# Recurrent scan: products by chunk of 64 rows or columns, three state buffers, and the second state update ahead of X3

## The chip, the cores and the metric

The kernel runs on one core of one Trainium2 chip. The metric is the device time of one execution in microseconds (us). TensorE (PE) multiplies, VectorE (DVE) and ScalarE (ACT) move and combine what it leaves in PSUM, GpSimd (POOL) does small copies and stores, and SyncE (SP) issues the loads.

## The reference

One layer of a hybrid encoder over 1024 tokens. Only its RWKV-7 scan is touched: for 2 directions and 8 heads of 64 channels, a state `S` of 64x64 is carried over the 1024 tokens.

```python
def step(S, inp):
    r_t, w_t, k_t, v_t, a_t, b_t = inp
    sa = jnp.einsum('dbhvk,dbhk->dbhv', S, a_t)
    S = S * w_t[..., None, :] + sa[..., None] * b_t[..., None, :] + v_t[..., None] * k_t[..., None, :]
    y = jnp.einsum('dbhvk,dbhk->dbhv', S, r_t)
    return S, y
S0 = jnp.zeros((2, B, H, N, N), jnp.float32)
_, ys = lax.scan(step, S0, xs)
```

Before the scan the layer projects its input, after it come a differential attention, the output projection, a mixture of 32 experts and a gate.

## The kernel before

`rwkv_scan` works in units. A unit is one tile of 128 channels (two heads, 64 rows each) and 128 tokens (two chunks of 64) for both directions; there are 4 x 8 = 32 units, and they are run as a first body, a loop of 15 passes with two bodies each, and two last bodies. Everything is float32.

A body does three things for different units at once, interleaved by hand in each engine's program:

- *front* of unit i: the inverse of a triangular matrix of each head, chunk and direction by repeated squaring. The helper `each` issues eight 64x64 products a step (four blocks, by two chunks: rows 0 to 63 and rows 64 to 127), `turned` the same with an identity. The steps d1 to x5 (`FP`, `FA`, `FV`) alternate: PE makes a product in a PSUM bank, ACT copies it (`copied`) or DVE adds it to X (`added`: x1, x2, x3, x4, x5), and PE goes on.
- *rest* of unit i-1: PE applies the inverse to the inputs (`xa,X`, bank pb6), ACT copies the result to `ua`; PE makes the transition matrices (`mt`, bank pb7), DVE masks them by head, POOL adds the identity (`mt1`); PE makes `yr` in pb5, ACT copies it to `ya`, PE transposes a half of it and DVE adds r (`rt`). Then `state(7, 0)` makes the state after the first chunk (three accumulating products for each direction: `ua`, `vt`, `mt1`), DVE scales it and masks it by head (`moved("mid", ...)`), `state(5, 1)` makes the second one, and `moved("end", ...)` carries it to the next unit. The output y is four products of `rt` with the states.
- *more*, for unit i+1: PE transposes the loaded operands (L428), ACT copies them (`ta`, `tv`, `b0`, `b1`), and `chunk_matrix` makes four matrices (`kj0`, `kj1`, `bj0`, `bj1`), which DVE masks with `causal`.

Products that belong to one chunk or one head use all 128 rows of the array: the other half of the operand is zero. ACT writes `bk` once for each chunk with the rows of the other chunk scaled to zero (L257), SP loads `byhead` with the rows of one head beside zeros that POOL wrote once, and `rt` has one tile for each direction and chunk, with zero columns for the other chunk. PE's order is the program's; every step waits with `wait_ge` on the count of another engine's steps (`Steps`, `Line`), and each DVE and ACT step also waits for the step before it on its own engine. There are two state buffers for each direction, `st[d][0]` and `st[d][1]`, and y reads both, so `end`, which overwrites the first, stands behind y on DVE.

SP issues ten loads for each unit: for each direction `opt`, two for `byhead`, `vc` and `ended`. ACT issues the zeroing of the experts' output, 2 MB a pass.

Of the kernel before, what the change touches and what calls it, by code (L numbers as in the profile page):

```python
# [15 lines left out]
P = 128  # L16
# [59 lines left out]
def rwkv_scan(nc, k, ops, vals, end_decay, y, yb):  # L76
# [4 lines left out]
    with ExitStack() as ctx:  # L81
# [4 lines left out]
        byhead = [[sb(f"byhead{s}{d}", [P, 4, P]) for d in dirs] for s in slots]  # L86
# [6 lines left out]
        bk = [sb(f"bk{s}", [P, 2, 2, 2, P]) for s in slots]  # L93
# [13 lines left out]
        rt = [[sb(f"rt{d}{c}", [P, P]) for c in range(2)] for d in dirs]  # L107
        st = [[sb(f"st{d}{n}", [P, P]) for n in range(2)] for d in dirs]
# [8 lines left out]
        zeroed, cleared, passed = sem("zeroed"), sem("cleared"), sem("s_passed")  # L117
# [7 lines left out]
        SA = Steps("ta0 tv0 b00 b01 ta1 tv1 b10 b11")  # L125
        SV = Steps("kj0 kj1 bj0 bj1 e0")
        SP = Steps("tm0 tm1 kj0 kj1 bj0 bj1")
# [4 lines left out]
        RV = Steps("mt rt00 rt01 rt10 rt11 mid0 mid1 y0 y1 end0 end1")  # L132
        RP = Steps("ua mt yr rt mid0 mid1 end0 end1 y0 y1")
        by_unit = lambda ps, d: ps[:, d * 2 * P:(d + 1) * 2 * P].rearrange("p (h k e) -> p h k e", h=2, k=2)
        quad = lambda ps: ps[:].rearrange("p (u n) -> p u n", u=4)
        blocks = lambda ps: ps[:, 0:4 * CHUNK].rearrange("p (u n) -> p u n", u=4)
        of_chunk = [slice(c * CHUNK, (c + 1) * CHUNK) for c in range(2)]
# [16 lines left out]
        def _(sp):  # L154
            with sp.Fori(0, RW_TILES) as c:
                with sp.Fori(0, PAIRS // 2) as j:
                    for s in slots:
# [5 lines left out]
                        for d in dirs:  # L163
# [3 lines left out]
                            for h in range(2):  # L167
                                rows = slice(h * HEAD, (h + 1) * HEAD)
                                sp.dma_start(byhead[s][d][rows, 2 * h:2 * h + 2, :],
                                             row(ops[d, h * HEAD:], chan, HEAD)[:, 0:2, tok]).then_inc(loaded[s], 16)  # L170
# [5 lines left out]
        def _(pool):  # L176
# [7 lines left out]
            for s in slots:  # L184
                for d in dirs:
                    pool.memset(byhead[s][d][:], 0.0)
            for d in dirs:
                for c in range(2):
                    last = pool.memset(rt[d][c][:], 0.0)
            last.then_inc(zeroed, 1)  # L190
            pool.wait_ge(zeroed, 1)
            for s in slots:
                pool.sem_inc(slot_free[s], 1)
            pool.sem_inc(yo_free, 2)

            def front(s, i, nth):

                pool.wait_ge(loaded[s], nth * 160 + 160)
# [6 lines left out]
                pool.wait_ge(start_pe, SP("bj1", i))  # L205
# [4 lines left out]
            def store(s, i, c, j, nth):  # L210
                pool.wait_ge(rest_dve, RV("mt", i))
                pool.tensor_tensor(mt1[:], mt[:].rearrange("p d c n -> p (d c) n"), four(k.ident[:]), ALU.add
                                   ).then_inc(mt1_made, 1)
                pool.wait_ge(rest_dve, RV("end1", i))
# [29 lines left out]
        def _(act):  # L244
# [4 lines left out]
            def transposes(d, s, i):  # L249
# [6 lines left out]
                for c in range(2):  # L256
                    line(f"b{d}{c}", nc.scalar.activation(bk[s][:, d, c, :, :], ps[:, 1:3, :], ACT.Copy,  # L257
                                                          scale=k.chunk_col[:, c:c + 1]))
# [55 lines left out]
        def _(dve):  # L314
# [3 lines left out]
            def chunk_matrix(at, s, i):  # L318
                line = Line(dve, start_dve, SV, i)
                line.at = at  # L320
                nm, t, n, d = (("kj0", kj, 6, 0), ("kj1", kj, 4, 1), ("bj0", bj, 2, 0), ("bj1", bj, 7, 1))[at]
                dve.wait_ge(start_pe, SP(nm, i))
                line(nm, masked(t[s][:, d, :, :], blocks(pb[n]), causal[:, d, :, :]))
# [9 lines left out]
            def body(s, i, front, rest, more):  # L333
# [7 lines left out]
                def moved(name, ps, n):  # L341

                    for d in dirs:
                        c = n if d == 0 else 1 - n
                        after(f"{name}{d}", nc.vector.scalar_tensor_tensor(
                            out=st[d][1 - n][:], in0=ps[:, d * P:(d + 1) * P], scalar=end_kept[r][:, d, c:c + 1],
                            in1=k.head_ones[:], op0=ALU.mult, op1=ALU.mult))
# [5 lines left out]
                if rest:  # L353
                    dve.wait_ge(rest_pe, RP("mt", i - 1))
                    after("mt", masked(mt[:].rearrange("p d c n -> p (d c) n"), quad(pb[7]), four(k.head_ones[:])))
# [3 lines left out]
                if rest:  # L359
                    dve.wait_ge(rest_pe, RP("rt", i - 1))  # L360
                    dve.wait_ge(kept, i)
                    for d in dirs:
                        for c in range(2):
                            cols = slice(c * CHUNK, (c + 1) * CHUNK)
                            after(f"rt{d}{c}", nc.vector.tensor_tensor(
                                rt[d][c][:, cols], pb[6][:, d * P + c * CHUNK:d * P + (c + 1) * CHUNK],
                                r_kept[r][:, d, cols], ALU.add))
                if rest:
                    dve.wait_ge(rest_pe, RP("mid1", i - 1))
                    moved("mid", pb[7], 0)  # L370
                if front:
                    added("x2", X2, pb[2], X1)
                if front:
                    added("x3", X3, pb[0], X2)
                if rest:

                    dve.wait_ge(rest_pe, RP("y1", i - 1))
                    dve.wait_ge(rest_act, RA("ya1", i - 1))
                    dve.wait_ge(yo_free, i)
                    for d in dirs:  # L380
                        after(f"y{d}", nc.vector.tensor_tensor(
                            yo[r][:, d, :], pb[6][:, d * P:(d + 1) * P],
                            ya[:, d, 0, :, :].rearrange("p h e -> p (h e)"), ALU.add))
                    moved("end", pb[5], 1)
# [15 lines left out]
        def _(pe):  # L400
# [30 lines left out]
            def chunk_matrix(at, s):  # L431
                ps, n, d = ((6, 3, 0), (4, 3, 1), (2, 2, 0), (7, 2, 1))[at]
                for c in of_chunk:
                    last = mm(blocks(pb[ps])[c], opt[s][d][:, n, c], byhead[s][d][:, :, c])
                sp(last)

            def body(s, i, front, rest, more):
# [8 lines left out]
                def state(ps, n):  # L446

# [2399 lines left out]
```

## Time and profile before

| | us |
|---|---|
| median of 3 runs | 3371.9 (3370.13 to 3376.21) |
| profiled execution, its own time | 3371.77 |
| profiled execution, first to last instruction | 3370.3 |
| scan, first loads to last store of y | 428.7 to 1105.8 |
| mean granted TensorE clock | 0.948 of full speed |

The scan is about a fifth of the span. The profile comes from one execution: a timeline row gives start, length, engine, line, operation and tiles, and in brackets the idle time of the engine before it and what ended that. A float32 product appears as two MATMUL records, so "x16" is eight products. Product ends are modelled; the distance from one row's start to the next row's start is what a step costs.

### The profile page before, as it was taken

The page shows a single profiled execution, that of the slowest core. Times are in us where ns is not written, and L with a number is a line of the kernel's source. Part 1 is how long each engine was busy: PE and PEld are TensorE (multiplying, and loading weights), DVE is VectorE, ACT ScalarE, POOL GpSimd, SP SyncE. Part 2 cuts the span into 40 slices and gives each one's busy share as a digit, 9 for nine tenths or more (in the row PEclk, how much of TensorE's full clock was granted, in tenths as well). Part 3 has the DMA queues.
Part 4 walks back from the last instruction along what each step waited for, and adds up shares of the span by engine and source line. Part 5 has one row for each costly group of instructions (what it writes and reads, how often), then busy time and mean ns, then how long its engine had stood idle before and what let it go on. Part 6 is the DMA issues. An engine that isn't in the chain of part 4 may idle for free. (4 is left out here: it accounts for less than half of the span.)

```text
span 3370.3 us, 63467 instructions
## 1 busy us (share of the span) xinstructions
PE 3034.6 (90%) x23034; PEld 2132.6 (63%) x23035; DVE 1906.5 (57%) x2699; ACT 1325.7 (39%) x1853; POOL 449.9 (13%) x606
## 2 busy tenths in 40 slices
PE   6999979999999688593999999999989999999968
PEld 4877758888887565482454554554546666666646
DVE  4578634444444477684464654554656666666665
ACT  3343334434443477451433332334334444444421
POOL 2324111111211000012010000100100000000030
PEclk8999989999999799796999999999999999999989
DMA  4233423333333210355677576576778999999964
GB/s 163 66 126 115 187 86 117 112 105 100 101 103 138 93 45 7 115 136 138 224 252 255 213 255 216 198 261 226 253 256 289 334 336 337 335 337 336 336 262 144
DMA packets 388520, 649.57 MB, mean 193 GB/s; under 512 B 44140, under 2 KB 140088, under 8 KB 387384
## 3 DMA queue, kind: packets, MB, share of 16 engines
q1 hardware_dynamic: 341480, 531.80, 45.3%
q10 hardware_dynamic: 21536, 65.02, 5.6%
q0 software_dynamic: 25424, 51.70, 4.8%
q8 instruction: 49, 0.80, 0.1%
q14 instruction: 31, 0.25, 0.0%
HBM read 539.05 MB, written 109.33 MB: 192 GB/s over the span
## 5 line engine op out<-in xcount | busy, mean ns | idle before, releaser
L1655 DVE TENSOR_TENSOR wrest<-wslot,whigh 128x2048 fp32r<-128x2048 f32 x264 | 586.7, 2283 | 10.7 <-ACT whigh L1572 10.0
L1572 ACT CAST whigh<-wslot 128x2048 fp32r<-128x2048 f32 x264 | 483.7, 1900 | 1.4 <-issue 1.4
L1874 PE MATMUL hc<-wslot,aTt 128*128 128x512 f32 x1024 | 455.9, 598 | 0.0
L1874 PEld LDWEIGHTS hc<-wslot,aTt 128*128 128x128 f32 x1024 | 186.8, 190 | 233.1 <-issue 212.6
L1822 PE MATMUL hc<-whigh,xparts 128*128 128x512 f32 x544 | 223.7, 411 | 0.0
L270 ACT COPY N<-pb 128x256 f32<-128x256 f32 x288 | 107.3, 373 | 278.1 <-PE pb L401 258.4
L1823 PE MATMUL hc<-wrest,xparts 128*128 128x512 f32 x544 | 216.5, 398 | 0.0
L1824 PE MATMUL hc<-whigh,xparts 128*128 128x512 f32 x544 | 216.3, 398 | 0.0
L1576 ACT ACTIVATE sig<-glu 128x512 f32<-128x512 f32 (+1 forms) x80 | 50.6, 632 | 400.4 <-DVE glu L1667 340.7
L1830 PE MATMUL hc<-whigh,xparts 128*128 128x512 f32 x480 | 196.3, 409 | 0.0
L1831 PE MATMUL hc<-whigh,xparts 128*128 128x512 f32 x480 | 190.2, 396 | 0.0
L339 DVE TENSOR_TENSOR X<-pb,X 128x256 f32<-128x256 f32 x160 | 67.9, 425 | 207.6 <-PE pb L401 207.6
L2695 PE MATMUL zp<-u_high,winh 128*128 128x512 f32 x432 | 173.6, 402 | 10.1 <-DVE winr L2507 10.1
L1669 DVE TENSOR_SCALAR lin<-hc 128x512 f32<-128x512 f32 x64 | 44.3, 691 | 224.1 <-PE hc L1824 175.9
L2695 PE MATMUL zp<-u_high,winr 128*128 128x512 f32 x432 | 169.2, 392 | 0.0
L2695 PE MATMUL zp<-u_rest,winh 128*128 128x512 f32 x432 | 169.2, 392 | 0.0
L1581 ACT COPY aTt<-etp 128x512 f32<-128x512 f32 x64 | 37.5, 587 | 329.0 <-PE etp L1801 329.0
L1520 POOL DMA_DIRECT2D gidx<-row_token x49 | 27.9, 569 | 849.2 <-issue 849.2
L1835 PE MATMUL hc<-wrest,xparts 128*128 128x512 f32 x480 | 125.9, 399 | 1.7
L1822 PEld LDWEIGHTS hc<-whigh,xparts 128*128 128x128 f32 x544 | 103.0, 189 | 37.7 <-issue 15.6
L1824 PEld LDWEIGHTS hc<-whigh,xparts 128*128 128x128 f32 x544 | 103.0, 189 | 25.0
L1823 PEld LDWEIGHTS hc<-wrest,xparts 128*128 128x128 f32 x544 | 103.2, 190 | 22.0
(416 smaller groups left out, 5940.8 us busy)
## 6 DMA issues: line engine op xcount, KB each, us to landing
wslot<-in_w SPq DMA_DIRECT2D x192, 2048.0 KB
expert_out<-zeros ACTq DMA_DIRECT2D x15, 2048.0 KB, 7.6
scan_ops<-res SPq DMA_DIRECT2D x8, 2048.0 KB, 9.6
opt<-scan_ops SPq DMA_DIRECT2D x64, 256.0 KB, 3.2
expert_out<-yo ACTq DMA_DIRECT2D x64, 256.0 KB, 7.2
win<-in_w_in SPq DMA_DIRECT2D x27, 512.0 KB, 4.1
byhead<-scan_ops SPq DMA_DIRECT2D x128, 64.0 KB, 2.8
wslot<-in_w_ple_gate SPq DMA_DIRECT2D x4, 2048.0 KB
```

Of the source, the lines that this page charges most:

```text
L270: line(name, nc.scalar.copy(out[:], blocks(ps)))
L339: line(name, nc.vector.tensor_tensor(out[:], blocks(ps), x[:], ALU.add))
L1572: nc.scalar.copy(part_of(w_high[c], h), part_of(w[c], h)).then_inc(high_made, 1)
L1655: nc.vector.tensor_tensor(part_of(w_rest[c], h), part_of(w[c], h), part_of(w_high[c], h), ALU.subtract).then_inc(rest_made, 1)
L1822: nc.tensor.matmul(hc[c][:], x[:, HIGH, q, :], w_high[c][:, q, :], start=False, stop=False)
L1823: nc.tensor.matmul(hc[c][:], x[:, HIGH, q, :], w_rest[c][:, q, :], start=False, stop=False)
L1824: last = nc.tensor.matmul(hc[c][:], x[:, REST, q, :], w_high[c][:, q, :], start=False, stop=(q == ND - 1))
L1830: nc.tensor.matmul(hc[c][:], x[:, HIGH, q, :], w_high[c][:, q, :], start=False, stop=False)
L1831: nc.tensor.matmul(hc[c][:], x[:, REST, q, :], w_high[c][:, q, :], start=False, stop=False)
L1835: last = nc.tensor.matmul(hc[c][:], x[:, HIGH, q, :], w_rest[c][:, q, :], start=False, stop=(q == ND - 1))
L1874: return nc.tensor.matmul(hc[c][:], aT[:, q, :], w[c][:, q, :], start=False, stop=(q == ND - 1))
L2695: last = nc.tensor.matmul(zp[q % 2][:, half], a[s][:, kt, :], b[:, kt, half], start=(kt == 0 and n == 0), stop=(kt == ND - 1 and n == 2))
```

## The change

Products of one chunk or one head take only the 64 rows, or write only the 64 columns, that they need:

- `byhead` and its loads go; `chunk_matrices` makes, for each direction, chunk and head, one product of 64 rows, 64 columns and 128 moving columns. Heads go to different banks, chunks to different output rows. Two steps of eight products (`kj` to pb6 and pb4, `bj` to pb2 and pb7) stand for four of two. Both `kj` masks of DVE now wait for the one step, both `bj` masks for the other.
- `bk` is copied once, without a scale. `mt` is four products of 64 rows with 128 moving columns, to pb7 and pb6, instead of two of 128 rows with 256, and DVE masks it in two steps.
- In `state` the `ua` and `vt` products take the 64 rows of the chunk. The two directions have different rows and different banks. The `mt1` products stay at 128 rows.
- `rt` is one tile, made by one DVE step instead of four; y is four products with 64 output rows each, and is added to `ya` by one DVE step instead of two.
- With three state buffers a direction, `end` no longer overwrites what y reads. DVE does it ahead of x3, and PE waits for it ahead of the step that uses bank pb1.
- POOL's eight memsets at the start of the scan go, and the count of loads is 96 instead of 160.

```diff
-                for c in range(2):
-                    line(f"b{d}{c}", nc.scalar.activation(bk[s][:, d, c, :, :], ps[:, 1:3, :], ACT.Copy,
-                                                          scale=k.chunk_col[:, c:c + 1]))
+                line(f"b{d}", nc.scalar.copy(bk[s][:, d, :, :], ps[:, 1:3, :]))
...
+        at_step = lambda s: (2 * s, 1, 2 - 2 * s)
+        state_at = lambda n, d: ((pb[7], pb[5]), (pb[5], pb[1]))[n][d][:, P * (n - n * d):P * (n - n * d) + P]
...
-            def chunk_matrix(at, s):
-                ps, n, d = ((6, 3, 0), (4, 3, 1), (2, 2, 0), (7, 2, 1))[at]
-                for c in of_chunk:
-                    last = mm(blocks(pb[ps])[c], opt[s][d][:, n, c], byhead[s][d][:, :, c])
+            def chunk_matrices(n, banks, s):
+                passed()
+                for d in dirs:
+                    for c in of_chunk:
+                        for h, ps in enumerate(banks):
+                            last = mm(by_dir(pb[ps])[c, d, :, :], opt[s][d][of_chunk[h], n, c],
+                                      opt[s][d][of_chunk[h], 0:2, c])
                 sp(last)
...
-                def state(ps, n):
-
+                def state(n):
+                    chunk = (n, 1 - n)
+                    passed()
                     for d in dirs:
-                        c = n if d == 0 else 1 - n
-                        out = pb[ps][:, d * P:(d + 1) * P]
-                        mm(out, bk[r][:, d, c, 0, :], flat(ua[:, d, 0, :, :]), True, False)
-                        mm(out, bk[r][:, d, c, 1, :], vt[r][:, d, :], False, False)
-                        rp(mm(out, mt1[:, 2 * d + c, :], st[d][n][:], False, True))
+                        c = of_chunk[chunk[d]]
+                        mm(state_at(n, d), bk[r][c, d, 0, :], flat(ua[c, d, 0, :, :]), True, False)
+                    for d in dirs:
+                        c = of_chunk[chunk[d]]
+                        mm(state_at(n, d), bk[r][c, d, 1, :], vt[r][c, d, :], False, False)
+                    for d in dirs:
+                        rp(mm(state_at(n, d), mt1[:, 2 * d + chunk[d], :], st[d][at_step(r)[n]][:], False, True))
...
+                    passed()
                     for d in dirs:
-                        last = mm(pb[7][:, d * 2 * P:(d + 1) * 2 * P], flat(ua[:, d, 1, :, :]), bk[r][:, d, :, 0, :])
+                        for n, c in enumerate(of_chunk):
+                            last = mm(pb[7 - n][:, d * P:(d + 1) * P], flat(ua[c, d, 1, :, :]), bk[r][c, d, 0, :])
                     rp(last)
...
                 if rest:
+                    passed()
                     for d in dirs:
-                        out = pb[6][:, d * P:(d + 1) * P]
-                        mm(out, rt[d][d][:], st[d][0][:], True, False)
-                        rp(mm(out, rt[d][1 - d][:], st[d][1][:], False, True))
+                        for n, c in enumerate(of_chunk):
+                            last = mm(pb[6][c, d * P:(d + 1) * P], rt[:, d, c], st[d][at_step(r)[n if d == 0 else 1 - n]][:])
+                    rp(last)
                 if front:
                     fv("x3")
+                    if rest:
+                        rv("end1")
                     fp(each(1, of(N1), of(X3)))
...
-                    chunk_matrix(0, 1 - s)
+                    chunk_matrices(3, (6, 4), 1 - s)
                 if front:
                     fa("t4")
                     fp(each(1, of(T4), of(Z2)))
                 if more:
-                    chunk_matrix(1, 1 - s)
-                    chunk_matrix(2, 1 - s)
-                    pe.wait_ge(start_act, SA("b01", i + 1))
-                    chunk_matrix(3, 1 - s)
+                    pe.wait_ge(start_act, SA("b0", i + 1))
+                    chunk_matrices(2, (2, 7), 1 - s)
```

On VectorE, in the first body of the loop, between the first scaled state and the output y (X_3 is the step x3, st the states, yo the output), the program before reads:

```order
L345 SCALAR_TENSOR_TENSOR st01<-pb7,end_kept0,head_ones 128x128
...
L339 TENSOR_TENSOR X_2<-pb2,X_1 128x256
...
L339 TENSOR_TENSOR X_3<-pb0,X_2 128x256
...
L381 TENSOR_TENSOR yo0<-pb6,ya 128x128
...
L345 SCALAR_TENSOR_TENSOR st00<-pb5,end_kept0,head_ones 128x128
...
L345 SCALAR_TENSOR_TENSOR st10<-pb5,end_kept0,head_ones 128x128
```

And the changed one, at the same place:

```order
L334 SCALAR_TENSOR_TENSOR st01<-pb7,end_kept0,head_ones 128x128
...
L328 TENSOR_TENSOR X_2<-pb2,X_1 128x256
...
L334 SCALAR_TENSOR_TENSOR st02<-pb5,end_kept0,head_ones 128x128
...
L334 SCALAR_TENSOR_TENSOR st12<-pb1,end_kept0,head_ones 128x128
...
L328 TENSOR_TENSOR X_3<-pb0,X_2 128x256
```

The two steps of `end` stand ahead of X_3 instead of behind y, and write the third buffer.

On TensorE, at the end of the same body, from the transposition of X_4 to the next unit's `xa` product (N_9 is the step x5's product), the program before reads:

```order
L401 MATMUL pb0<-ident_c,X_4 64x64 x8
L401 MATMUL pb6<-byhead00,opt00 64x256 x2
...
L401 MATMUL pb1<-N_9,N_11 64x64 x8
L401 MATMUL pb4<-byhead01,opt01 64x256 x2
L401 MATMUL pb2<-byhead00,opt00 64x256 x2
...
L401 MATMUL pb7<-byhead01,opt01 64x256 x2
...
L401 MATMUL pb6<-xa1,X_51 64x128 x8
```

And the changed one (of each eight products the first two are shown):

```order
L384 MATMUL pb0<-ident_c,X_4 64x64 x8
L384 MATMUL pb6<-opt00 64x128
L384 MATMUL pb4<-opt00 64x128
...
L384 MATMUL pb1<-N_9,N_11 64x64 x8
...
L384 MATMUL pb2<-opt00 64x128
L384 MATMUL pb7<-opt00 64x128
...
L384 MATMUL pb6<-xa1,X_51 64x128 x8
```

Behind the last 64x64 step of the inverse PE has eight products of 128 moving columns instead of six of 256.

## Rows read from the trace of the kernel before

**Rows 1.** Windows: busy us and records by engine, granted clock, DMA share, GB/s.

```profile
446.00:460.00 14.00, 12.29 (x264) 10.11 (x264) 4.24 (x10) 6.39 (x19) 0.37 (x1) 1.00 0.26 78
...
600.00:700.00 100.00, 97.60 (x1827) 83.52 (x1825) 44.94 (x119) 40.42 (x109) 19.30 (x40) 1.00 0.32 95
...
1096.00:1100.00 4.00, 2.79 (x14) 2.52 (x15) 0.87 (x3) 0.00 (x0) 0.00 (x0) 0.63 0.01 4
```

**Rows 2.** Tile mt on DVE, 600 to 900 us: lengths, first and last start.

```profile
L316 DVE TENSOR_TENSOR mt<-pb,head_ones x15: 690/690/694, 608.6 to 890.6; 128x512 f32<-128x512 f32 x15
```

**Rows 3.** Timeline of PE, parts of one unit: start, length, group.

```profile
704.01 0.68 PE L401 MATMUL pb<-N 64*64 64x64 f32 x16
704.62 1.51 PE L401 MATMUL pb<-byhead,opt 128*64 128x256 f32 x12
706.07 1.09 PE L401 MATMUL pb<-xa,X 64*64 64x128 f32 x16
706.99 0.67 PE L401 MATMUL pb<-ident_c,bj 64*64 64x64 f32 x16
708.11 1.12 PE L401 MATMUL pb<-bk,ua 128*128 128x256 f32 x4 [0.45 <-ACT ua L275]
709.16 0.68 PE L401 MATMUL pb<-N,X_e 64*64 64x64 f32 x16
...
713.26 0.39 PE L401 MATMUL pb<-ua,bk 128*128 128x128 f32 x2
...
714.69 0.68 PE L401 MATMUL pb<-N 64*64 64x64 f32 x16
...
715.77 0.49 PE L401 MATMUL pb<-ua,bk 128*128 128x128 f32 x2
716.10 0.39 PE L401 MATMUL pb<-vt,bk 128*128 128x128 f32 x2
716.32 0.39 PE L401 MATMUL pb<-st,mt 128*128 128x128 f32 x2
...
717.30 0.68 PE L401 MATMUL pb<-X,N 64*64 64x64 f32 x16
717.92 1.16 PE L401 MATMUL pb<-st,rt 128*128 128x128 f32 x8
719.00 0.68 PE L401 MATMUL pb<-X,N 64*64 64x64 f32 x16
```

**Rows 4.** Timeline of DVE, the same unit.

```profile
714.84 0.74 DVE L345 SCALAR_TENSOR_TENSOR st<-pb,end_kept,head_ones 128x128 f32<-128x128 f32 x2
...
718.03 0.42 DVE L339 TENSOR_TENSOR X<-pb,X 128x256 f32<-128x256 f32 x1 [1.72 <-PE pb L401]
```

**Rows 5.** Timeline of ACT, the same unit.

```profile
703.01 0.85 ACT L270 COPY N<-pb 128x256 f32<-128x256 f32 x2
...
707.20 0.78 ACT L275 COPY ua<-pb 128x256 f32<-128x256 f32 x2 [1.66 <-PE pb L401]
```

**Rows 6.** PE outside the scan: one timeline row, one group of instructions (busy, mean ns).

```profile
1200.96 1.99 PE L888 MATMUL sp<-kn,qn 64*128 64x512 f32 x8
```

```profile
L1850 PE MATMUL hc<-wslot,xtail 128*32 128x512 f32 x1024 | 115.0, 602 | 0.0
```

**Rows 7.** Timeline of all engines at the start of the scan.

```profile
425.88 1.92 POOL L186 MEMSET byhead<- 128x512 f32 x4
...
428.69 0.66 SPq L166 DMA_DIRECT2D opt<-scan_ops  x1
429.46 1.48 SPq L169 DMA_DIRECT2D byhead<-scan_ops  x2
...
437.32 0.87 PE L428 MATMUL pb<-ident,opt 128*128 128x128 f32 x3 [20.42 <-DMA ended<-end_decay]
```

**Rows 8.** Timeline of all engines at the end of the scan.

```profile
1096.32 0.46 PE L401 MATMUL pb<-ua,bk 128*128 128x128 f32 x2 [1.24 <-DVE rt L365]
...
1105.82 1.09 POOL L217 DMA_DIRECT2D scan_y<-yo  x2 [11.46 <-DVE st L345]
```

More of the change, by code:

```diff
@@ L92, in rwkv_scan @@
         vt = [sb(f"vt{s}", [P, 2, P]) for s in slots]
-        bk = [sb(f"bk{s}", [P, 2, 2, 2, P]) for s in slots]
+        bk = [sb(f"bk{s}", [P, 2, 2, P]) for s in slots]
         xa = [sb(f"xa{s}", [P, 2, 2, 2, HEAD]) for s in slots]
@@ L106, in rwkv_scan @@
         mt1 = sb("mt1", [P, 4, P])
-        rt = [[sb(f"rt{d}{c}", [P, P]) for c in range(2)] for d in dirs]
-        st = [[sb(f"st{d}{n}", [P, P]) for n in range(2)] for d in dirs]
+        rt = sb("rt", [P, 2, P])
+        st = [[sb(f"st{d}{n}", [P, P]) for n in range(3)] for d in dirs]
         pb = [ctx.enter_context(nc.psum_tensor(f"pb{n}", [P, HALF], F32)) for n in range(8)]
@@ L166, in _ @@
                             sp.dma_start(opt[s][d][:], src).then_inc(loaded[s], 16)
[L167 to L170, printed above, removed]
                             sp.dma_start(vc[s][d][:], row(vals, chan, P)[:, tok]).then_inc(loaded[s], 16)
@@ L354, in body @@
                     dve.wait_ge(rest_pe, RP("mt", i - 1))
-                    after("mt", masked(mt[:].rearrange("p d c n -> p (d c) n"), quad(pb[7]), four(k.head_ones[:])))
+                    for c in range(2):
+                        after(f"mt{c}", masked(mt[:, :, c, :], quad(pb[7 - c])[:, 0:2, :],
+                                               k.head_ones[:].unsqueeze(1).to_broadcast([P, 2, P])))
                 if front:
@@ L361, in body @@
                     dve.wait_ge(kept, i)
[L362 to L370, printed above, removed]
+                    after("rt", nc.vector.tensor_tensor(rt[:], quad(pb[6])[:, 0:2, :], r_kept[r][:], ALU.add))
+                    moved("mid", 0)
                 if front:
                     added("x2", X2, pb[2], X1)
+                if rest:
+                    moved("end", 1)
                 if front:
@@ L375, in body @@
                 if rest:
-                    dve.wait_ge(rest_pe, RP("y1", i - 1))
+                    dve.wait_ge(rest_pe, RP("y", i - 1))
                     dve.wait_ge(rest_act, RA("ya1", i - 1))
                     dve.wait_ge(yo_free, i)
[L380 to L384, printed above, removed]
+                    after("y", nc.vector.tensor_tensor(yo[r][:], quad(pb[6])[:, 0:2, :],
+                                                       ya[:, :, 0, :, :].rearrange("p d h e -> p d (h e)"), ALU.add))
                 if front:
@@ L497, in body @@
                     ra("ya1")
+                    rv("mt1")
                     for d in dirs:
@@ L501, in body @@
                     pe.wait_ge(mt1_made, i)
-                    if not front:
-                        rv("rt11")
-                    state(7, 0)
+                    state(0)
                 if front:
@@ L511, in body @@
                     rv("mid1")
-                    state(5, 1)
+                    state(1)
                 if front:
@@ L547, in body @@
                 if more:
-                    chunk_matrix(1, 1 - s)
-                    chunk_matrix(2, 1 - s)
-                    pe.wait_ge(start_act, SA("b01", i + 1))
-                    chunk_matrix(3, 1 - s)
+                    pe.wait_ge(start_act, SA("b0", i + 1))
+                    chunk_matrices(2, (2, 7), 1 - s)
             def start(s, i):
-                pe.wait_ge(loaded[s], 160)
+                pe.wait_ge(loaded[s], 96)
                 for d in dirs:
                     transposes(d, s)
-                for at in range(3):
-                    chunk_matrix(at, s)
-                pe.wait_ge(start_act, SA("b01", i))
-                chunk_matrix(3, s)
-            pe.wait_ge(zeroed, 1)
+                chunk_matrices(3, (6, 4), s)
+                pe.wait_ge(start_act, SA("b0", i))
+                chunk_matrices(2, (2, 7), s)
             pe.wait_ge(cleared, 2)
```

47 lines of the change are left out of this document (21 added, 26 removed).

## The prediction

> **What bounds the kernel now.** Only the scan changes, so I read the windows of the scan first: PE is busy 97.60 of 100 us, at a granted clock of 1.00, while DVE has 44.94 and ACT 40.42 [rows 1]. So a unit's period is PE's own list of steps, and PE time taken out of it comes off the kernel, until another engine's answer is late. The period comes from the 15 mt steps of DVE: 608.6 to 890.6 us are 14 periods, 20.14 us each [rows 2]. Then I walked one unit on PE's timeline [rows 3], from start to start, and beside each step looked at how late the DVE or ACT answer that it needs is [rows 4, 5]. The start and the end of the scan, where little overlaps, stand apart [rows 7, 8].
>
> Four prices serve throughout. A full product of 128 moving columns costs 0.22 us (716.10 to 716.32), so two of 256 columns are 0.89. A step of eight 64x64 products costs about 0.5 us; eight with 128 moving columns cost 0.92 (706.07 to 706.99) [rows 3]. An answer begins 0.21 us after PE's step ends (xa ends at 706.99, ACT starts at 707.20), and PE starts 0.13 us after an answer (707.98 to 708.11) [rows 3, 5]. Six products of 256 columns and 64 output columns take 1.45 us where three pairs side by side are 1.34 (three times 0.445), and mt takes 1.05 where two are 0.89 [rows 3]: about 0.1 us for each change between array shapes. The Trainium skill (TensorEngine Tiling (Array Packing), Tiling Modes, Key Properties) says that changing the tiling mode drains the engine; it speaks against a change that puts more shapes in a row. Without that price the sum below would be 12 us lower.
>
> **Do half-size products run side by side?** This decides most. Two kinds of pair are in the trace. Products of 64 rows and 128 columns, in different row halves: four of 512 moving columns took 1.99 us where full price is 16 times 0.22, 3.56 [rows 6]. So the mt products and the first two pairs of each state should cost half. Products with all rows and different output columns: 512 with four column positions took 115.0 us, 0.22 each instead of 0.89 [rows 6]. So y should cost half too. What no row shows is four 64x64 tiles at once, two of them sharing rows and two sharing columns, as in chunk_matrices; the steps of the inverse pair only (rows 0 to 63 with output 0 to 63, and the other two halves). The bounds are two at once, 0.92 us for eight (as xa), and four at once, 0.47. I take four, since rows and columns each overlap alone, and the banks of the two row halves differ. The Trainium skill (the same page, Available Configurations) lists 64x64 as four tiles; with it the sum is mine, with two at once 3306.
>
> **The steady unit, step by step.**
>
> *mt.* 1.05 us becomes two pairs, 0.45, and two changes of shape, 0.2: 0.40 saved. Its start does not move against xa: it waits for both ua copies (0.21 + 0.78 + 0.13 behind xa), as now. DVE's mask is two steps of 0.42 us instead of one of 0.69 and POOL's addition follows; that answer is now over a microsecond early for the first state, which has yr and three steps of the inverse ahead of it, so these cost nothing.
>
> *First state.* 1.43 us (713.26 to 714.69) becomes two pairs, two full products and three changes: 0.45 + 0.44 + 0.3 = 1.19. Saved 0.24. The next state still starts 1.08 us later: the two inverse steps between take that, and DVE's mid answer needs 0.21 + 0.74 + 0.13 from the end of the products [rows 3, 4]. The one DVE step for rt leaves this answer free of a queue.
>
> *Second state.* 1.53 us (715.77 to 717.30; its first product took 0.33 instead of 0.22, a wait for mid) becomes 1.19: 0.34 saved.
>
> *From there to the step N1 with X3.* Now 1.70 us (717.30 to 719.00): one inverse step of 0.62 and y, 1.08, and x3 is finished at 718.45, half a microsecond before PE goes on [rows 4]. With y halved PE would be there after 0.62 + 0.45 + 0.2. But DVE now does end first. Counted from the start of the inverse step, end starts at 0.11 (0.21 behind the products, which end 0.1 ahead of the next shape), ends at 0.85, x3 runs from 0.89 to 1.31, and PE goes on at 1.44. Saved 0.26, not 0.43: end ahead of x3 puts a wait of 0.17 us here. The inverse steps and both transposes behind it stand queued on PE. The new wait for end itself is covered by this one for x3.
>
> *The end of the unit.* The step T4 needs ACT's second copy, which ends at 703.86 [rows 5]; PE began at 704.01. The shorter first chunk step can't bring it forward (0.04 us at most), and PE waits some 0.2 us. Behind T4, DVE's x5 is next on the path: T4's 0.47, 0.21, 0.42, 0.13, so xa starts 1.23 us behind T4's start, with the second chunk step (0.5) hidden under that wait. It was 2.06 (704.01 to 706.07). Saved 0.83. With two tiles at once the first chunk step delays T4 by 0.2 and xa starts 1.39 behind it: saved 0.47.
> The transposition of bj behind xa stays bound by DVE's queue (x5 and three masks in a row), but is finished before ua.
>
> Sum: 0.40 + 0.24 + 0.34 + 0.26 + 0.83 + 0.04 = 2.1 us. The period goes to 18.0 us, 30 times: **63 us**.
>
> **Once only.** The start: POOL's memsets from 425.88 go, and the first load can be issued 2.5 us earlier than 428.69. Two byhead loads a direction take 1.48 us of SP's issue, with a gap like the 0.11 behind the first load for each, 3.4 for both directions [rows 7]. So 5.9 us earlier, and the chunk products of the first unit, alone on PE, another 0.8 by estimate (four steps of 0.45 become two of 0.47): 6.7. The first body has only the gain of its end, 0.8; the body behind the loop has all but that, 1.2. The last body has no front to hide anything: mt saves 0.4, the first state no longer waits for the four rt steps (1.24 us idle [rows 8]), and the shorter states and y and the order of end and y another 3 to 4. The clock falls there (0.63 at 1096 to 1100 [rows 1]) and will still. I take 5 of bounds 3 and 6.5. Together 13.7 us.
>
> ACT loses a scaled copy of each direction, SP and DMA the byhead loads; neither is waited for in the loop, so nothing comes of them.
>
> Total 76.7 us. The profiled execution took 3371.77, practically the median: **3295 us**.
>
> **The rivals.**
>
> *Two tiles at once* in the chunk steps. 2.1 becomes 1.75 a unit: 3306. For it: all 64x64 steps seen pair only. Against it: each kind of sharing overlaps by itself.
>
> *The row pairs don't overlap when they are short.* In the attention 512 moving columns follow each load of weights, here only 128. If the loads of the two row halves queue for each other, nothing of the overlap may be left: mt costs 0.89 + 0.2, and each state six full products and three changes, 1.64: instead of 0.98 these three lose 0.36. That leaves 0.76 a unit: 3336. Against it: eight 64x64 products with their loads fit into 0.5 us, so loads do overlap where both halves differ.
>
> *Answers later than counted.* DVE's masks take two blocks of 128 elements instead of one of 256, PE has more waits, and four gaps are now set by DVE. If each is 0.15 us worse: 0.6 a unit, 3314.
>
> *The clock falls, and the kernel is slower.* The new gaps (0.26 at xa, 0.5 ahead of the bj transposition, 0.1 at mt, 0.2 at T4, 0.2 at N1) leave PE 93% busy. If the granted clock went to 1.2 GHz in every unit, its gain would be gone from 4.2 us at the lower clock on, each such us costing half of one; at half of each 18 us it loses 4.5 and keeps none of 2.1: 30 times 2.4 more and 13.7 less, 3430. Against it: at 88% busy, in front-only work with gaps, the clock held at 1.00 [rows 1].
>
> *The states' bounds below:* if a change of shape inside them costs nothing, both save 0.2 more: 3283.
>
> **How the numbers follow.** Forecast, with four at once and shape changes between 0 and 0.1: 0.52. Two at once: 0.18. Later answers: 0.13. Row pairs serial: 0.11. Clock or a stall of unknown kind: 0.04, and another 0.02 for nothing measurable. The range 3279 to 3325 takes in the first three, a little more than 8 in 10 before their own tails, and leaves out the serial row pairs and what is worse. Only under 3365 is faster, and 0.2% (about 7 us) is what a measurement of this kernel can tell: faster 0.94, same 0.02, slower 0.04.
>
> **What would show it.** Period of mt on DVE 18.0 us; eight chunk products in about 0.5 us (0.9 would be two at once); a state from first product to the next step 1.2 us (1.6 would be serial pairs); N1 with X3 1.4 us behind the step before y, with a wait for DVE X ahead of it; xa with a wait for X of about 0.3; the first transposes near 431.4 us. The prediction is wrong if the clock in the scan is below 1.00, or if a wait of over 0.5 us stands on PE anywhere but ahead of the bj transposition.

## The result and the profile after

The changed kernel takes 3332.85 us (median of 4 runs, 3329.16 to 3333.01) against 3371.04: a ratio of 0.9884, 95% interval 0.9872 to 0.9897. It is 38 us faster; 77 were forecast, and 3332.85 lies outside the range of 3279 to 3325. The profiled execution took 3329.16 us, its span is 3327.6.

Windows of the changed kernel (busy us and records of PE, PEld, DVE, ACT and POOL, granted clock, DMA share, GB/s); the second row answers to the middle one of [rows 1]:

```profile
436.00:443.00 7.00, 6.01 (x106) 5.88 (x108) 1.51 (x4) 1.74 (x5) 0.86 (x5) 0.53 0.28 73
...
600.00:700.00 100.00, 93.97 (x2049) 80.83 (x2043) 45.56 (x112) 36.80 (x106) 20.33 (x42) 1.00 0.32 103
...
1046.00:1056.00 10.00, 7.68 (x84) 6.58 (x80) 1.27 (x3) 1.12 (x3) 1.26 (x1) 0.50 0.01 2
```

In the loop PE is 94% busy instead of 97.6, at the full clock. At both ends of the scan it is near half (0.53 and 0.50). The tile mt on DVE, 600 to 900 us, answers to [rows 2]:

```profile
L304 DVE TENSOR_TENSOR mt<-pb,head_ones x32: 423/424/426, 613.8 to 896.0; 128x256 f32<-128x256 f32 x32
```

The 32 steps are 16 pairs; the last start belongs to the second of a pair, 0.46 us behind the first, so 15 periods are 281.7 us: 18.8 us each, where 18.0 was forecast and 20.14 measured before. PE's timeline over one such unit answers to [rows 3]:

```profile
692.29 0.49 PE L384 MATMUL pb<-ua,bk 64*128 64x128 f32 x4
692.62 0.39 PE L384 MATMUL pb<-vt,bk 64*128 64x128 f32 x4
692.94 0.71 PE L384 MATMUL pb<-st,mt 128*128 128x128 f32 x4
693.58 0.68 PE L384 MATMUL pb<-N 64*64 64x64 f32 x16
...
694.66 0.49 PE L384 MATMUL pb<-ua,bk 64*128 64x128 f32 x4
...
695.94 0.68 PE L384 MATMUL pb<-X,N 64*64 64x64 f32 x16
696.55 0.66 PE L384 MATMUL pb<-st,rt 128*64 128x128 f32 x8
697.62 0.68 PE L384 MATMUL pb<-X,N 64*64 64x64 f32 x16 [0.41 <-DVE X L328]
...
701.87 0.32 PE L384 MATMUL pb<-opt 64*64 64x128 f32 x1
...
701.98 0.61 PE L384 MATMUL pb<-opt 64*64 64x128 f32 x14
702.73 0.59 PE L384 MATMUL pb<-N 64*64 64x64 f32 x13
...
704.12 1.09 PE L384 MATMUL pb<-xa,X 64*64 64x128 f32 x16 [0.27 <-DVE X L328]
...
706.26 0.72 PE L384 MATMUL pb<-bk,ua 64*128 64x128 f32 x8
706.90 0.68 PE L384 MATMUL pb<-N,X_e 64*64 64x64 f32 x16
...
716.28 0.68 PE L384 MATMUL pb<-X,N 64*64 64x64 f32 x16 [0.27 <-DVE X L328]
```

The last row belongs to the next unit. DVE's timeline around its step x3 answers to [rows 4]:

```profile
696.05 0.74 DVE L334 SCALAR_TENSOR_TENSOR st<-pb,end_kept,head_ones 128x128 f32<-128x128 f32 x2 [0.85 <-PE pb L384]
696.91 0.42 DVE L328 TENSOR_TENSOR X<-pb,X 128x256 f32<-128x256 f32 x1
```

Start to start, in us, the unit is:

| stretch | before | forecast | after |
|---|---|---|---|
| xa to mt | 2.04 | 2.04 | 2.14 |
| mt to the first inverse step | 1.05 | 0.65 | 0.64 |
| from there to the first state | 4.10 | 4.10 | 4.19 |
| first state to second | 2.51 | 2.27 | 2.37 |
| second state to the inverse step behind it | 1.53 | 1.19 | 1.28 |
| from there to N1 with X3 | 1.70 | 1.44 | 1.68 |
| from there to T4 | 5.13 | 5.09 | 5.11 |
| T4 to the next xa | 2.06 | 1.23 | 1.39 |
| sum | 20.12 | 18.01 | 18.80 |

Two rows of the last column differ between the two bodies of a pass. N1 with X3 stands 1.68 us behind the step before y in one body and 1.54 in the other (714.74 to 716.28). From mt to the first inverse step it is 0.64 in one and 0.73 in the other (687.37 to 688.10). On average they are 1.6 and 0.69, and the other rows repeat in every unit.

Outside the steady units PE's timeline shows what was not forecast: long idle stretches that nothing in the profile ends ("issue"), one behind the loop's entry and two behind its exit:

```profile
461.94 1.44 PE L384 MATMUL pb<-N 64*64 64x64 f32 x23 [4.29 <-issue]
...
1033.57 0.45 PE L384 MATMUL pb<-X,N 64*64 64x64 f32 x8 [1.20 <-issue]
...
1045.49 1.12 PE L384 MATMUL pb<-ident_c,X 64*64 64x64 f32 x16 [4.94 <-issue]
...
1048.97 1.97 PE L384 MATMUL pb<-xa,X 64*64 64x128 f32 x16 [0.63 <-issue]
```

The same places before (the last xa there stands at 1089.08 and takes 1.09, at full clock):

```profile
468.61 0.32 PE L401 MATMUL pb<-X,N 64*64 64x64 f32 x2 [3.19 <-issue]
...
1076.60 0.33 PE L401 MATMUL pb<-X,N 64*64 64x64 f32 x4 [1.09 <-issue]
```

The start and the end of the scan after, against [rows 7, 8]:

```profile
430.01 0.87 PE L411 MATMUL pb<-ident,opt 128*128 128x128 f32 x3 [15.00 <-DMA ended<-end_decay]
...
1065.10 1.09 POOL L207 DMA_DIRECT2D scan_y<-yo  x2 [9.59 <-DVE yo L366]
```

The last store of y comes 40.7 us earlier (1105.82 to 1065.10). By stretches: PE's start 7.3, of which 1.9 are the stage before the scan; the first unit -1.0 (21.11 us from PE's start to the first xa, then 22.12); the 30 periods to the last front 39.2 (in them the first body of the loop, xa to xa, takes 25.84 where it took 25.21, so it gains nothing); the body behind the loop -5.4 (xa to xa, 20.38, then 25.80); the last body 0.6 (16.74, then 16.13).

### The profile page after: what moved, and what is told of

The parts are those of the page before. It is cut to its first block and busy times, and to the rows that moved or that the text cites. A ratio compares the mean times of both kernels' runs of the same rounds, so it can differ in the third digit from the quotient of the medians.

```text
span 3327.6 us, 64228 instructions
## 1 busy us (share of the span) xinstructions
PE 2974.3 (89%) x23674; PEld 2085.8 (63%) x23675; DVE 1890.6 (57%) x2603; ACT 1288.7 (39%) x1789; POOL 446.7 (13%) x598
## 5 line engine op out<-in xcount | busy, mean ns | idle before, releaser
L384 PE MATMUL pb<-X,N 64*64 64x64 f32 x2560 | 106.5, 222 | 13.0 <-DVE X L328 11.2
```

The source lines that it names most:

```text
L384: mm = lambda out, lhsT, rhs, start=True, stop=True: nc.tensor.matmul(out, lhsT, rhs, start=start, stop=stop)
```

## The experiments

All times are medians; each ratio is to the kernel before on the same chip.

### The chunk products alone

The kernel before, with only the two steps of eight products, their masks by head, and no byhead.

```diff
-                    chunk_matrix(1, 1 - s)
-                    chunk_matrix(2, 1 - s)
                     pe.wait_ge(start_act, SA("b01", i + 1))
-                    chunk_matrix(3, 1 - s)
+                    chunk_matrices(2, (2, 7), 1 - s)
```

> The kernel before with the chunk part of the change alone: no byhead, no loads for it, chunk products as two steps of eight 64x64 products, their masks by head. States, mt, rt, y, the two state buffers and the place of end stay. By the rows of the changed kernel this part gives the whole of 2.06 to 1.39 us between T4 and xa and an earlier start by some 5 us: a period of 19.45 us, 3345. If four tiles at once needed the rest of the change, it would give less than 10 us.

3344.59 us, ratio 0.9926 (0.9911 to 0.9942). The mt masks give the period:

```profile
L309 DVE TENSOR_TENSOR mt<-pb,head_ones x15: 692/692/693, 616.7 to 890.0; 128x512 f32<-128x512 f32 x15
```

14 periods of 19.52 us, within 0.07 of what was expected. This part alone gives 25 of the 38 us. The shorter period is 0.62 us of that for each unit, some 19 us. It also has none of the idle stretches of several microseconds: PE's longest one that nothing ends is 0.64 us. So its 25 us hold a gain at the loop's entry (19.7 us from xa to xa, 25.21 before) that the changed kernel lacks.

### What a pair of 64-row products costs

```diff
-                        mm(state_at(n, d), bk[r][c, d, 0, :], flat(ua[c, d, 0, :, :]), True, False)
+                        mm(state_at(n, d)[:, 0:HEAD], bk[r][c, d, 0, :], ua[c, d, 0, 0, :], True, False)
```

and the same for the `vt` and `mt1` products.

> The changed kernel, where all products of the states have 64 moving columns instead of 128, so half of each state is left out. It tells what a pair of products of 64 rows costs: 0.32 us were measured where half of two full products is 0.22. Theory A (the pair is bound by the loads of its weights, 128 columns each): a pair stays at 0.28 to 0.32 us, and the two full products at the end of a state at 0.3 or more together. Theory B (bound by the moving columns, which overlap only in part): a pair falls to 0.16 to 0.2 us.

PE's timeline of one state:

```profile
694.92 0.44 PE L384 MATMUL pb<-ua,bk 64*128 64x64 f32 x4
695.19 0.39 PE L384 MATMUL pb<-vt,bk 64*128 64x64 f32 x4
695.51 0.66 PE L384 MATMUL pb<-st,mt 128*128 128x64 f32 x4
696.10 0.68 PE L384 MATMUL pb<-N 64*64 64x64 f32 x16
```

The distances are 0.27, 0.32 and 0.59 us; in the changed kernel they are 0.33, 0.32 and 0.64. Half the moving columns take 0.11 of 1.29 us away, and the `vt` pair costs the same. The row of the weight loads (PEld) for that pair is as long in the changed kernel (first) as here (second):

```profile
692.51 0.31 PEld L384 LDWEIGHTS pb<-vt,bk 64*128 64x128 f32 x4
...
695.14 0.31 PEld L384 LDWEIGHTS pb<-vt,bk 64*128 64x128 f32 x4
```

A fixed price of each record is no rival: the four records of a pair take 0.32 us, 0.08 each, while the sixteen of an inverse step, with 64 columns of weights, take about 0.5, 0.03 each. So the moving columns do not set the pair's price, and theory A holds as far as it can be read: the loads of 128 columns of weights do. No run changes the columns of weights by themselves. This kernel's single time was 3298.74 us; it is no measure of the change, since it computes half of each state.

### Two waits in a row

```diff
-                    fv("x3")
                     if rest:
                         rv("end1")
+                    fv("x3")
```

and likewise kj0 ahead of t4 and x5, and b1 ahead of ua. At ua the increment of a semaphore that stood behind both waits (`passed`) is ahead of ua's wait now too, so two instructions are moved there.

> The changed kernel with the order of three pairs of waits on TensorE turned round, so that the answer that comes last is waited for last: end ahead of x3, the kj0 mask ahead of x5, the b1 copy ahead of ua. Theory A (a second wait behind the one that is late costs PE some 0.12 us each, since it is worked through only then): PE starts 0.13 to 0.15 us behind x3 instead of 0.29, and as much behind x5 instead of 0.25; the period falls from 18.80 to about 18.45 us, and the time by 10 us, to 3322. Theory B (the answers themselves take longer to arrive): nothing changes, 18.80 us and 3333.

3330.55 us, ratio 0.9888 (0.9861 to 0.9915): no gain that can be told. But the local effect is there, and what took it back. PE's timeline:

```profile
689.88 0.72 PE L384 MATMUL pb<-bk,ua 64*128 64x128 f32 x8
690.79 0.68 PE L384 MATMUL pb<-N,X_e 64*64 64x64 f32 x16 [0.19 <-DVE N L304]
...
698.63 0.68 PE L384 MATMUL pb<-X,N 64*64 64x64 f32 x16
...
700.17 0.68 PE L384 MATMUL pb<-X,N 64*64 64x64 f32 x16 [0.27 <-DVE X L328]
...
706.58 1.09 PE L384 MATMUL pb<-xa,X 64*64 64x128 f32 x16 [0.17 <-DVE X L328]
```

From the step before y to N1 it is 1.54 instead of 1.68, now in both bodies, and xa waits 0.17 instead of 0.27. Yet mt to the first inverse step has grown from 0.64 to 0.91 (to 0.77 in the other body), with a wait for N that was not there. The period is 18.7 us, and not 18.45. So theory A holds at xa and in the body that had 1.68, and its sum does not. Why the other body starts N1 in time with the old order is not shown. DVE's chain could set the period next. That was tested by taking a link out of it.

```diff
                 if more:
-                    chunk_matrix(0, 1 - s, i + 1)
+                    for at in (0, 1):
+                        chunk_matrix(at, 1 - s, i + 1)
                 if front:
                     added("x5", X5[s], pb[1], X4)
                 if more:
-                    for at in (1, 2, 3):
+                    for at in (2, 3):
                         chunk_matrix(at, 1 - s, i + 1)
```

> The changed kernel with the turned waits of e1_waits, and with DVE's mask of kj1 ahead of x5 instead of behind it (both kj masks wait for one step now, and DVE is idle there). Theory A (in e1_waits the shorter waits were given back because DVE's chain of x5 and three masks sets the transposition of bj, and by it d0 and the first inverse step): with one mask fewer in that chain PE no longer waits for bj behind xa nor for N ahead of the first inverse step, the period falls from 18.8 to 18.5 us, and the time to 3324. Theory B (the period is bound elsewhere): it stays at 18.77 as in e1_waits, 3331.

3325.82 us, ratio 0.987 (0.9855 to 0.9885), and mt:

```profile
L304 DVE TENSOR_TENSOR mt<-pb,head_ones x32: 425/425/425, 612.7 to 892.0; 128x256 f32<-128x256 f32 x32
```

15 periods of 18.59 us (18.5 expected). The wait for bj, 32 times and 10.0 us in all in the changed kernel, is there once. The chain of x5 and three masks was the second bound, worth 0.1 us a period behind the turned waits. PE now waits more for x5 itself, 0.39 at xa.

### The place of end

First only DVE's order is undone, with the third buffer and bank pb1 kept:

```diff
-                if rest:
-                    moved("end", 1)
                 if front:
                     added("x3", X3, pb[0], X2)
+                if rest:
+                    moved("end", 1)
```

> The changed kernel with DVE's end behind x3 again, three buffers and bank pb1 kept, so the next inverse step must wait for end. Theory A (that step needs both answers, and end can't be hidden): it starts 2.2 us behind the step before y instead of 1.68, the period is 19.3 us, the time 16 us more, 3348. Theory B (DVE's order does not matter, since both answers are waited for): no change, 3333.

3348.9 us, ratio 0.9932 (0.9912 to 0.9953), 16 us slower than the changed kernel. PE's timeline:

```profile
706.42 0.68 PE L384 MATMUL pb<-X,N 64*64 64x64 f32 x16
707.03 0.66 PE L384 MATMUL pb<-st,rt 128*64 128x128 f32 x8
```

and one unit earlier, where y and N1 stand in the same order:

```profile
687.69 0.66 PE L384 MATMUL pb<-st,rt 128*64 128x128 f32 x8
689.20 0.68 PE L384 MATMUL pb<-X,N 64*64 64x64 f32 x16 [0.85 <-DVE st L334]
```

0.61 and 1.51: 2.12 us against 1.68 there. The other body has 2.16 (706.42 to 708.58) against 1.54. On average that is 0.53 us a unit, 16 us in 30. With pb1, end ahead of x3 is the better order, since N1 needs both. Then the need itself is taken away: the second state goes to the free half of pb7, x3 comes first, and PE waits for end only ahead of the next transposes.

```diff
-        state_at = lambda n, d: ((pb[7], pb[5]), (pb[5], pb[1]))[n][d][:, P * (n - n * d):P * (n - n * d) + P]
+        state_at = lambda n, d: ((pb[7], pb[5]), (pb[5], pb[7]))[n][d][:, P * n:P * n + P]
```

> The changed kernel with the second state of the backward direction in the free half of bank pb7 instead of pb1. Nothing of the inverse's next step then needs the states read, so DVE does x3 first and end behind it, and PE waits for end only ahead of the next unit's transposes. Theory A (end ahead of x3 took back the gain of y): the step N1 with X3 starts 1.28 us behind the step before y instead of 1.68, the period is 18.4 us, the time 12 us less, 3321. Theory B (that step is late for another reason, PE's own switching of shapes): 1.6 us and 3333 remain.

3319.0 us, ratio 0.9861 (0.9833 to 0.9889): 14 us less by the medians, 8 by the ratios, 0.31 us a period. PE's timeline:

```profile
694.04 0.68 PE L384 MATMUL pb<-X,N 64*64 64x64 f32 x16
694.65 0.66 PE L384 MATMUL pb<-st,rt 128*64 128x128 f32 x8
695.34 0.68 PE L384 MATMUL pb<-X,N 64*64 64x64 f32 x16
```

1.30 us instead of 1.68 and 1.54, 0.31 on average, and no idle time. This is the gain of the halved y, which the wait for end had taken.

### The idle stretches at the ends

```diff
                 zero_rows(j * per_loop * P, per_loop)
+                zero_some(j * more_rows + LOOPS * per_loop * P, more_rows)
...
-            zero_rows(LOOPS * per_loop * P, ROWS // P - LOOPS * per_loop)
+            zero_some(ROWS - left % LOOPS, left % LOOPS)
```

> The changed kernel with the zeroing of the experts' output spread evenly: 119 more rows in each of the 15 passes, 7 rows behind the loop, instead of one 7.3 MB transfer when the loop is left. Theory A (this transfer holds all DMA engines, and TensorE's instructions of the last bodies arrive late behind it, after which the clock falls): the idle stretch of 4.94 us at the end is gone or under 1.5 us, the last body and the tail run longer at the full clock, the scan ends 8 to 10 us earlier, 3324. Theory B (the length of the straight code alone is the cause): the stretch remains, 3333. The period is 18.8 us in both.

3324.88 us, ratio 0.9868 (0.9853 to 0.9883), so 8 us less than the changed kernel by the medians, 5 by the ratios. The stretches at the end:

```profile
1046.54 0.89 PE L390 MATMUL pb<-ident_c,X 64*64 64x64 f32 x16 [3.29 <-issue]
```

The stretch of 1.20 us is gone, the one of 4.94 shrank to 3.29 with the DMA engines nearly idle. Theory A is half right: the burst lengthens the stretch, and is not its cause. The clock falls behind it as before.

> The kernel before with the same even spread of the zeroing. Theory A: its last bodies have one idle stretch of 1.09 us, so only 1 to 3 us are to be had, 3369. If it gains as much as the changed kernel does by the spread (8 or more), the burst has nothing to do with the gain that is missing at the end.

With the same diff the kernel before took 3366.31 us, ratio 0.9988 (0.9979 to 0.9997): 4 us, a little more than expected. The burst costs both kernels something. Only what the changed kernel gains beyond these 4 us, 1 to 4 us, can be put down to the change.

```diff
-            with pe.Fori(0, UNITS // 2 - 1) as j:
+            with pe.Fori(0, UNITS // 2 - 2) as j:
...
+            nth = lambda s, i: UNITS // 2 - 1
+            body(1, UNITS - 3, True, True, True)
+            body(0, UNITS - 2, True, True, True)
```

> The changed kernel with one pass of TensorE's loop written out behind it: two more bodies of straight code, which run while only 2 MB of zeroing is under way, and the same burst at the end. Theory A (late instructions need the burst): the two bodies add stretches of under 2 us in all, the 4.94 us at the end stay. Theory B (straight code is fetched too slowly as such): each of the two bodies has a stretch of 1 to 5 us, and the time grows by 4 to 10 us, to 3338 to 3343.

3332.07 us in one run. Neither theory: the two added bodies have stretches of 1.44, 0.27 and 0.47 us, and the last one is 3.05 instead of 4.94 and stands in another step:

```profile
1038.90 0.48 PE L384 MATMUL pb<-vt,bk 64*128 64x128 f32 x2 [3.05 <-issue]
```

So the position of the code in the program came under suspicion. It is changed here, with the same instructions in all units:

```diff
+            for _ in range(64):
+                passed()
             pe.wait_ge(cleared, 2)
             start(0, 0)
```

> The changed kernel with 64 more instructions that only raise an unused semaphore, on TensorE ahead of the first unit, where it waits for loads anyway. Nothing in the loop or behind it differs, but all of it stands 64 instructions later in TensorE's program. Theory A (the idle stretches without a releaser, 4.29 us behind the loop's entry and 4.94 us in the last body, are late instructions, and their place and length hang on where the program is cut into 16 KB pieces): both move to other steps and change by over 1 us, and the time by the same. Theory B (they belong to those steps): they stay at 4.3 and 4.9 us, at the same steps, 3329 to 3333.

```profile
462.24 0.37 PE L384 MATMUL pb<-ua,bj 64*64 64x128 f32 x1 [4.28 <-issue]
...
1034.22 0.72 PE L384 MATMUL pb<-vt,bk 64*128 64x128 f32 x3 [2.93 <-issue]
...
1046.86 1.09 PE L384 MATMUL pb<-xa,X 64*64 64x128 f32 x16 [0.63 <-issue]
```

The entry's stretch moved to another step and kept its length; at the end one of 2.93 us in the second state stands for the two of 1.20 and 4.94, the last xa runs at full clock (1.09 instead of 1.97), and the single time is 3321.9 us, below every run of the changed kernel. Its ratio to the one run of the kernel before on that chip (3368.13) is 0.9863.

> The same with 128 instructions. Theory A: places and lengths differ from the changed kernel and from the run with 64, by steps that lie about twice as far ahead. Theory B: the same places and lengths as the changed kernel.

Here the entry has 0.66 and 0.36 us instead of 4.29, the end 2.45. From PE's first product to the last store it takes 625.3 us (441.36 to 1066.7), where the changed kernel takes 635.7 (430.0 to 1065.7, both by the second store). The single time, 3334.08, does not show it: the 128 instructions themselves delay PE's start by 11 us. They start from 421.7 to 441.1, 0.15 us apart, where 64 of them are through at 430.9, about when the loads have landed and PE starts (431.14).

```profile
441.36 0.88 PE L411 MATMUL pb<-ident,opt 128*128 128x128 f32 x3 [25.42 <-issue]
...
467.59 0.34 PE L384 MATMUL pb<-N,X_e 64*64 64x64 f32 x5 [0.66 <-issue]
...
1037.14 0.39 PE L384 MATMUL pb<-N 64*64 64x64 f32 x7 [2.45 <-issue]
```

Theory A holds in what it says of place and length: they hang on where the code lies. The DMA view shows what ends them. Instructions come as single packets of 16 KB, and in the changed kernel one such packet lies between 459.6 and 460.7 (first line), and one between 1042.9 and 1044.0 (second line):

```profile
q8 instruction: 1, 0.02, 5.6%
...
q8 instruction: 1, 0.02, 5.3%
```

PE had run dry at 457.65 and 1040.55, and goes on at 461.94 and 1045.49, 1.3 and 1.6 us behind the landings. The same holds inside the scan for every stretch over 0.64 us that nothing in the profile ends, in the kernel before and in all the runs here, but for the 25.42 us of the 128 instructions: PE goes on 1.2 to 1.6 us behind a packet. So what PE waits for in these stretches are instructions. Why the two packets set out only 2.0 and 2.4 us after PE has run dry was not tried.

### All of it

The changed kernel with the bank, the kj1 mask, the turned waits and the spread zeroing.

> The changed kernel with the state in the free half of pb7 and end behind x3 (e2_bank), the kj1 mask ahead of x5 and turned waits (e6_masks), and the even zeroing (e3_zero_spread). If the three causes are separate the gains add: a period of 18.2 to 18.3 us, 14 + 4 to 8 + 8 us off the changed kernel, 3303 to 3308. If they stand in each other's way, it ends near 3315.

3316.16 us, ratio 0.984 (0.9824 to 0.9856): 17 us less than the changed kernel, but only 3 less than the bank alone, which their intervals can't tell. The period is 18.36 us (18.47 with the bank alone):

```profile
L310 DVE TENSOR_TENSOR mt<-pb,head_ones x32: 424/425/426, 613.8 to 889.6; 128x256 f32<-128x256 f32 x32
```

The gains stand in each other's way. With x3 out of N1's way and the masks moved, PE waits 0.39 us for x5 ahead of xa and 0.27 for ua ahead of mt, so these answers set the period there. It is the fastest of the complete kernels by its median, and faster than the kernel before and the changed one.

## Why the prediction was wrong

What held: that PE's list, with a few gaps for answers, sets the period; four 64x64 tiles at once (the first eight chunk products lie between 701.87 and 702.59, 0.72 us from first start to last end, where the eight of xa, two at once, take 1.09); the two unchanged stretches; the earlier start of PE (5.4 us without the 1.9 of the stage before, 5.9 said); no fall of the clock in the loop. The 0.40 of mt came out too (0.41, from 1.05 to 0.64), but by luck: two pairs at the 0.32 us found below make 0.64 alone, and nothing of the 0.2 for changes of shape is seen there.

The step that failed first is **the price of a half-height pair**. I took half of two full products, 0.22, from products of 512 moving columns. With 128 moving columns it is 0.32 (692.29, 692.62, 692.94). The shortened kernel shows that the columns hardly matter, which leaves the loads of weights. From the transposes to the end of the first state it was 0.27 + 1.43 = 1.70 us, and is 0.37 + 1.29 = 1.66: 0.04 saved where 0.24 were in the sum. The second state saved 0.25 of 0.34. The Trainium skill (TensorEngine Tiling (Array Packing), Overview, Theoretical Speedup) gives a speedup of up to 2 for one small dimension. Here it was 0.44 to 0.32, 1.4, which stays within that. My rival "row pairs serial" named the cause, and its 0.44 was too much: it would be 1.64 a state.

The second is **N1 with X3**: 0.26 in the sum, 0.02 measured in one body and 0.16 in the other. That DVE's end and x3 would be late was worked out, 1.44 us. But x3 began 0.97 us behind the step before y (695.94 to 696.91) and not 0.89. And in one body PE, let go by x3, still had the wait for end to work through: it started 0.29 us behind x3 (697.33 to 697.62) instead of 0.13. The turned waits give that 0.14 back; in the other body PE started 0.15 behind x3 in any case. The third is the same thing at **T4 to xa**, 0.67 of 0.83, xa standing 0.25 behind x5 with a further wait for kj0 between; and 0.1 at mt, where a wait and an increment stand behind ua's answer. The rival "answers later than counted" had 0.15 for each of four gaps, 0.6 in all, for the wrong reason: DVE's two-block masks take the 0.42 they were given, and it was mostly PE's start that was late.

Together these are 0.77 us a period, 23 us. Of them 0.28 stand at the states, 0.16 on average at N1, 0.16 at xa and 0.14 around mt.

The last, as large as half of that, are **the terms that come once**. 13.7 us were forecast, and nothing came of them in sum: 5.4 at the start and 0.6 at the end, less 1.0 and 5.4. PE's start was right. In the first unit the two chunk steps saved 0.74 us as said (3.88 before, 3.14 now, to the transposition of bj). But that transposition starts at 435.02 now, and the steps behind it run at a granted clock of 0.53 (436 to 443). Before, it started at 443.07, with the clock at 1.00 from there on. So the unit lost 1.0 us instead of gaining 1.6. The body behind the loop lost 5.4 instead of gaining 1.2, and the tail gained 0.6 of 5: the stretches of 1.20 and 4.94 us, and half clock behind them (0.50 from 1046). At the entry 4.29 us stand for 3.19, and with the half clock behind them that body gained nothing. I had looked at the windows of the loop, and at the ends only for what the change removes; the 3.19 and 1.09 us of idle time without a releaser stood in PE's timeline of before and were not in the sum at all. Both things named as signs of a wrong prediction came, outside the steady units: a clock below 1.00 in the scan, and waits of over 0.5 us on PE. The runs with 64 and 128 idle instructions put the price of the stretches in the changed kernel at 7 to 10 us, by luck of position.

One addition is untested. The change puts six increments of an unused semaphore into each unit of PE (the `passed()` lines of the diff; 768 in all for 576). In a row they start 0.15 us apart, and no run takes them out.

Not settled is why PE idles for 4.29 us at the entry, which neither the spread zeroing nor 64 instructions change, and 128 do. The 2 MB of zeroing that each pass begins with fill the DMA engines there (share 1.04 at 456 to 460). With 128 instructions they do too (1.07 at 468 to 472), and PE idles for 0.66 us; no run takes them away. Nor is it settled what the single runs of the shifts would be as medians.

## What to carry to other kernels

What halving the rows of a product pays depends on its moving columns: with 512 of them two pairs took 1.99 us for 3.56, with 128 one pair took 0.32 for 0.44. Take the price of a pair from one with as few columns. Where a step waits for several answers, wait last for the one that comes last, and look at which bank or buffer makes it wait at all: moving one result to a free half bank gave more than all reordering. Idle time without a releaser on straight code is a term like any other, and can change by microseconds with nothing but the position of the code. Look at both bodies of an unrolled pass before a number is taken from one.

## What the hardware did that I had not expected

- Two products of 64 rows, 128 columns of weights and 128 moving columns, in different row halves, cost 0.32 us, and still 0.32 for the second pair with 64 moving columns. Two full products with 64 moving columns stay at 0.59 us with their changes of shape, 0.64 with 128.
- Eight products on four 64x64 tiles and 128 moving columns lie within 0.72 us at full clock, where eight on two tiles take 1.09. Both chunk steps together, 32 records, took 1.61 us at the start of the scan, at a granted clock of 0.66.
- PE begins 0.13 to 0.15 us behind the answer it waits for. At xa it begins 0.25 behind it when another wait, already fulfilled, stands between, and at N1 0.29, but there in one of the two bodies only.
- PE's instructions come in packets of 16 KB. Where PE runs dry it goes on 1.2 to 1.6 us behind the landing of one.
- With 64 instructions without effect on the work, ahead of it, the changed kernel took 3321.9 us in one run, against 3329.16 to 3333.01 without, and 128 delayed PE's first product by 11 us; they start 0.15 us apart.
